# Loading whole 48 KB-a-row expert matrices into two adjacent ring units instead of in two halves

## The chip, the cores and the metric

The kernel runs on 1 core of one Trainium2 chip. The metric is the device time of one execution in microseconds (us). The engines of the core that matter here: TensorE (PE in the profile; its weight loads are PEld) multiplies, VectorE (DVE) and ScalarE (ACT) move results out of PSUM and do elementwise work, GpSimd (POOL) does some elementwise work and the indirect gathers, and SyncE (SP) issues nearly all plain transfers. The transfers of the core run on 16 DMA engines.

## The reference, cut to what matters

One encoder layer on 512 tokens of 2048 features, all in float32. A first stage mixes tokens (w_in, four mixers, w_out, norms). Then each token goes to 2 of 32 experts, and each expert is a gated MLP:

```python
def expert_block(args):
    xblk, e = args
    a = jax.nn.silu(xblk @ w_gate[e]) * (xblk @ w_up[e])
    return a @ w_down[e]
```

w_gate[e] and w_up[e] are 2048 x 768, w_down[e] is 768 x 2048, so each is 6 MB and the 32 experts together are 604 MB. The results are weighted, summed per token, added to x and normed.

## The kernel before

**Stages.** Up to about 560 us the kernel runs the first stage and the routing. Then it goes through the 32 experts in order, two experts (i, b = 0 and 1) making a pair that shares one gather of token rows. After the last expert come sums, the final norm and the stores.

**Units.** Each expert's weights are cut into six units ("tiles" in the code, `PARTS = 6`) of 3 MB: parts 0 and 1 are the two halves of w_gate, 2 and 3 of w_up, 4 and 5 of w_down. A half of w_gate is 8 of each partition's 16 rows, so 24 KB a partition; a half of w_down is 3 rows of 8 KB, again 24 KB. Tile n is part n mod 6 of expert n // 6; only the last twelve stand in another order (`TAIL`): parts 0 to 3 of expert 30, parts 0 to 3 of expert 31, then 4 and 5 of expert 30 (tiles 188 and 189), and last w_down of expert 31 (tiles 190 and 191), which comes by output columns in five smaller pieces (`LAST`).

**The ring.** The units land in places of 24 KB a partition: six for the first six tiles, of which the sixth is used once, then five (`RING = 5`) in turn (`slot_of`). The places lie scattered over the regions of SBUF between other arrays, some of them side by side, some not. `tile(n)` on SP issues the load of tile n (`weight`, L392 for parts 0 to 3, L394 for 4 and 5); each place has a semaphore `tile_landed`. TensorE raises `tile_used` by one after the last matmul on a tile. SP's loop waits for it before each load: from tile 11 on, tile n is issued when tile n-5 has been used; tiles 6 to 10 when tiles 0 to 4 have been used. Tile 4 is issued late, since its place holds a routing array until the first gather is through. SP issues in program order, so one wait holds back all that stands behind it.

**TensorE's order.** For expert e it runs `gate_up` on parts 0 to 3 (L1203, 16 matmuls into each half of the array, 32 in the rows), with the `combine` of the pair before (L1141) after two of them, then for even e the `plan` of the next pair (L1115), the transposes of the next token rows (L1126), the transposes of the activation (L1212), and `down` on parts 4 and 5 (L1221, 24 matmuls in the rows). At the end `down_early` (L1163) multiplies tiles 188 and 189, `down_last` (L1176) takes the five pieces as they land, and `sum_last` (L1152) adds rows up. Before each part, `landed(n)` waits for that tile's semaphore.

**Other transfers.** One gather of token rows for each pair of experts (POOL, L549) and the final norm's weights (L448, issued by SP behind tile 11) share the DMA engines.

Of the kernel before, what the change touches and what calls it, by code (L numbers as in the profile page):

```python
# [6 lines left out]
F32 = mybir.dt.float32  # L23
# [7 lines left out]
P = 128  # L31
T = 512
D = 2048
# [3 lines left out]
NT = T // P  # L37
KT = D // P
# [30 lines left out]
PARTS = 6  # L69
RING = 5  # L70
TILES = E * PARTS
PAIRS = E // 2
# [9 lines left out]
def added(c, t):  # L82
    return ADDS.index((c, t)) + 1


def nth_tile(n):
    return divmod(n, PARTS) if n < TILES - 2 * PARTS else TAIL[n - (TILES - 2 * PARTS)]
# [8 lines left out]
def build(nc, x, mix_norm, w_in, w_fourier, w_spatial, b_spatial, conv_w, w_pool, pool_scale, out_norm,  # L96
# [3 lines left out]
    with ctx:  # L100
        def sem(name):
            return ctx.enter_context(nc.semaphore(name))
# [5 lines left out]
        with ExitStack() as first:  # L108
            _, split_h, split_w0, split_w1 = [first.enter_context(nc.sbuf_tensor(f"split_{name}", [P, R], F32R))
                                              for name in ("x", "h", "w0", "w1")]  # L110
        regions = [ctx.enter_context(nc.sbuf_tensor(f"region_{name}", [P, n], F32))
                   for name, n in (("x", R), ("h", R), ("w0", R), ("w1", R), ("rest", 53200 - 4 * R))]
# [76 lines left out]
        asg = at(o, NT, 2, 3); o += NA * 3  # L189
        asg_split = split_w1[:, 31 * KB:31 * KB + NA * 6].rearrange("p (a b c) -> p a b c", a=NT, b=2)  # L190
        slot = at(o, NT, 2); o += NA
# [12 lines left out]
        aT_last = at(W1 + 24 * KB, HF // P, P)  # L204
        hg = at(H + 24 * KB, D)
        x2T = at(ZD, NT, 4, P)
# [3 lines left out]
        m_hi, m_lo = ([split_w0[:, o + c * D // 2:o + (c + 1) * D // 2] for c in (0, 1)] for o in (0, 8 * KB))  # L210
        back = [split_w0[:, o:o + T] for o in (16 * KB, 18 * KB)]
        final_row = at(W0 + 20 * KB, D)
        pick = split_w0[:, 28 * KB:32 * KB].rearrange("p (a b) -> p a b", a=NA)
        hTe = at(W1 + 24 * KB, KT, SLOTS)
        act = at(W1 + 28 * KB, HF)
        aT = at(W1 + 28 * KB + HF, HF // P, P)
        gained = at(RAWS, NT, FINAL)
        junk3 = [at(H + t * 4 * KB, HALF) for t in range(6)]
        junk4 = at(RAWS + 16 * KB, D)

        o = W1 + 24 * KB
        prod = at(o, NT, G, EG); o += NT * E
# [18 lines left out]
        over_v = at(o, E); o += E  # L241
        assert o <= Z, (o, Z)
        split_cmp = at(W0 + 24 * KB, E, NSPLIT)
        id_cmp = at(W0 + 26 * KB, OVER, E)
        zero32 = at(W0 + 25 * KB, E)

        def slot_of(n):
            return n if n <= RING else (n - RING - 1) % RING

# [12 lines left out]
        wu_v = w_up[0].rearrange("e (p k) n -> e p k n", k=KT)  # L262
        wdn_v = w_down[0].rearrange("e (q p k) n -> e q p k n", q=2, p=P)
        x_v = x[0].rearrange("(t p) n -> p t n", p=P)
# [11 lines left out]
        final_landed = sem("final_landed")  # L276
        tile_landed = [sem(f"tile_landed{s}") for s in range(RING + 1)]
        last_landed = [sem(f"last_landed{k}") for k in range(len(LAST))]
# [52 lines left out]
        def _(sp):  # L331
# [56 lines left out]
            def weight(expert, part, slot, landed):  # L388
                if part < 4:
                    src = (wg_v, wu_v)[part // 2]  # L390
                    q = part % 2
                    sp.dma_start(ring_gu[slot], src[expert, :, q * QK:(q + 1) * QK, :]).then_inc(landed, 16)  # L392
                else:
                    sp.dma_start(ring_down[slot], wdn_v[expert, part - 4]).then_inc(landed, 16)  # L394

            def tile(n):
                s = slot_of(n)
                weight(*nth_tile(n), s, tile_landed[s])

# [35 lines left out]

            for n in range(RING + 1, TILES):
                sp.wait_ge(tile_used, n - RING if n <= 2 * RING else n - RING + 1)
                if n >= TILES - 2:
                    for piece, (c, first, last) in enumerate(LAST):
                        if c == n - (TILES - 2):  # L440
                            q, k = first // DK, slice(first % DK, (last - 1) % DK + 1)
                            sp.dma_start(ring_last[slot_of(n)][:, first:last, :],
                                         wdn_v[E - 1, q, :, k, c * HALF:(c + 1) * HALF]).then_inc(last_landed[piece], 16)
                else:
                    tile(n)
                if n == 2 * RING + 1:
                    sp.wait_ge(over_ready, 1)
                    sp.dma_start(final_row, final_norm.rearrange("(a n) -> a n", a=1).to_broadcast([P, D]))\  # L448
                        .then_inc(final_landed, 16)

            n_over = sp.value_load(over_i[0:1, OVER:OVER + 1], min_val=0, max_val=OVER)
# [342 lines left out]
        def _(pe):  # L794
# [373 lines left out]
            def down_last(pieces):  # L1168
                for piece in pieces:
                    c, first, last = LAST[piece]  # L1170
                    pe.wait_ge(last_landed[piece], 16)
                    for k in range(first, last):
                        q, kk = divmod(k, DK)
                        for n in (0, 1):
                            g = 1 ^ n
                            mm = t_.matmul(ps[g * SLOTS:(g + 1) * SLOTS, c, :], aT_last[:, kk, q * SLOTS:(q + 1) * SLOTS],  # L1176
                                           ring_last[slot_of(TILES - 2 + c)][:, k, n * 512:(n + 1) * 512],
                                           start=(k == 0), stop=(k == 2 * DK - 1))
                    if last == 2 * DK:
                        mm.then_inc(last_down, 1)  # L1180
# [45 lines left out]
            def landed(n):  # L1226
                s = slot_of(n)
                pe.wait_ge(tile_landed[s], 16 if n <= RING else 16 * ((n - 1) // RING + 1))
                return s

# [605 lines left out]
```

## Time and profile before

| | us |
|---|---|
| median of 3 runs | 2021.51 |
| lowest and highest run | 2021.49, 2022.3 |
| span of the profiled execution | 2020.3 |
| TensorE busy | 1848.6 (92%) |
| VectorE, ScalarE, GpSimd busy | 594.9, 182.7, 249.7 |
| moved by DMA | 681.12 MB, 337 GB/s over the span |

The profile is of one execution; times in it are counted from the span's start. The "slices" cut the span in 40 equal parts and give the busy share of each in tenths. The DMA share of a stretch is the mean busy share of the 16 DMA engines; it can read a little over 1, since packets overlap. A packet is one contiguous piece that an engine moves.

### The profile page before, as it was taken

The page shows a single profiled execution, that of the slowest core. Times are in us where ns is not written, and L with a number is a line of the kernel's source. Part 1 is how long each engine was busy: PE and PEld are TensorE (multiplying, and loading weights), DVE is VectorE, ACT ScalarE, POOL GpSimd, SP SyncE. Part 2 cuts the span into 40 slices and gives each one's busy share as a digit, 9 for nine tenths or more (in the row PEclk, how much of TensorE's full clock was granted, in tenths as well). Part 3 has the DMA queues.
Part 4 walks back from the last instruction along what each step waited for, and adds up shares of the span by engine and source line. Part 5 has one row for each costly group of instructions (what it writes and reads, how often), then busy time and mean ns, then how long its engine had stood idle before and what let it go on. Part 6 is the DMA issues. An engine that isn't in the chain of part 4 may idle for free.

```text
span 2020.3 us, 20896 instructions
## 1 busy us (share of the span) xinstructions
PE 1848.6 (92%) x9414; PEld 1053.7 (52%) x9414; DVE 594.9 (29%) x839; ACT 182.7 (9%) x274; POOL 249.7 (12%) x100
## 2 busy tenths in 40 slices
PE   8999999999969999898988989989889989898896
PEld 7887878788844444344333434434344444433342
DVE  3221656621142223222222223222212312222224
ACT  4000110101110000000000010000001000000003
POOL 4333535434200000000000000000000000000001
PEclk9999999999979999999999999999999999999998
DMA  7222133443389999999999999999999999999995
GB/s 275 83 79 84 63 104 89 164 173 122 112 330 430 428 431 429 428 430 428 430 431 429 430 428 431 428 430 428 431 429 429 429 430 430 429 429 430 429 428 215
DMA packets 68746, 681.12 MB, mean 337 GB/s; under 512 B 10352, under 2 KB 13616, under 8 KB 42416
## 3 DMA queue, kind: packets, MB, share of 16 engines
q1 hardware_dynamic: 65792, 671.16, 79.7%
q0 software_dynamic: 2304, 8.39, 1.0%
q8 instruction: 76, 1.25, 0.3%
q10 hardware_dynamic: 560, 0.21, 0.0%
q14 instruction: 14, 0.11, 0.0%
HBM read 679.73 MB, written 8.39 MB: 341 GB/s over the span
## 4 chain that ended last, share of the span: by engine, by line
PE 54%; DMA 44%; DVE 1%; ACT 1%; issue 0%; SPq 0%; DVEq 0%; ACTq 0%
DMA region_rest<-in_w_gate 25%; PE banks L1203 20%; PE banks L814 15%; PE banks L1008 9%; DMA region_w<-in_w_gate 8%; DMA region_h<-in_w_gate 6%; PE banks L1141 3%; DMA region_rest<-in_w_up 3%; PE banks L1221 2%; DMA region_rest<-in_w_down 1%; PE banks L892 1%; PE banks L904 1%; PE banks L841 1%; DMA region_h<-x_rows,region_rest 1%; PE banks L1126 0%; PE banks L1039 0%
## 5 line engine op out<-in xcount | busy, mean ns | idle before, releaser
L1203 PE MATMUL banks<-region_rest,region_w 128*64 128x384 f32 x2464 | 423.9, 498 | 60.5 <-DMA region_rest<-in_w_gate 47.1
L1203 PEld LDWEIGHTS banks<-region_rest,region_w 128*64 128x64 f32 x2464 | 185.5, 139 | 290.5 <-issue 222.5
L1659 DVE TENSOR_TENSOR region_x<-banks,region_x 128x1024 f32<-128x1024 f32 x120 | 141.3, 1219 | 596.1 <-PE banks L1141 596.1
L814 PE MATMUL banks<-split_h,split_w 128*128 128x512 f32 x864 | 273.6, 394 | 0.5 <-DVE split_w L1311 0.5
L494 POOL TENSOR_TENSOR split_w<-region_rest,split_w 128x2048 fp32r<-128x2048 f32 x42 | 196.9, 4688 | 302.8 <-DVE split_w L1318 302.8
L1221 PE MATMUL banks<-region_rest,region_w 128*64 128x512 f32 x864 | 205.3, 630 | 17.9 <-DVE region_w L1685 12.3
L814 PEld LDWEIGHTS banks<-split_h,split_w 128*128 128x128 f32 x864 | 162.2, 188 | 35.1 <-issue 1.0
L549 POOL DMA_INDIRECT region_h<-x_rows,region_rest x16 | 16.0, 1002 | 1270.8 <-PE banks L1126 1259.7
L814 PE MATMUL banks<-split_w 128*128 128x512 f32 x432 | 168.2, 389 | 0.0
L1203 PE MATMUL banks<-region_w 128*64 128x384 f32 x832 | 144.8, 502 | 20.2 <-DMA region_w<-in_w_gate 17.7
L1008 PE MATMUL banks<-split_w,split_h 128*128 128x512 f32 x512 | 159.2, 392 | 0.0
L1203 PE MATMUL banks<-region_h,region_w 128*64 128x384 f32 x800 | 134.3, 488 | 15.6 <-DMA region_h<-in_w_gate 11.9
L1221 PEld LDWEIGHTS banks<-region_rest,region_w 128*64 128x64 f32 x864 | 62.4, 144 | 147.9 <-issue 116.6
L1665 DVE TENSOR_TENSOR split_w<-banks,split_w 64x1024 fp32r<-64x1024 f32 x60 | 73.2, 1220 | 184.6 <-ACT split_w L709 183.7
L1141 PE MATMUL banks<-split_w 128*128 128x512 f32 x480 | 126.7, 406 | 0.0
L1318 DVE CAST split_w<-region_rest 128x2048 fp32r<-128x2048 f32 x43 | 53.1, 1235 | 209.7 <-PE banks L814 118.5
L1203 PEld LDWEIGHTS banks<-region_w 128*64 128x64 f32 x832 | 62.9, 140 | 98.8 <-issue 79.9
L1141 PEld LDWEIGHTS banks<-split_w 128*128 128x128 f32 x480 | 85.4, 188 | 51.6 <-issue 35.9
L1008 PEld LDWEIGHTS banks<-split_w,split_h 128*128 128x128 f32 x512 | 95.4, 188 | 22.5 <-issue 3.1
L1203 PEld LDWEIGHTS banks<-region_h,region_w 128*64 128x64 f32 x800 | 58.6, 137 | 88.6 <-issue 68.1
L715 ACT ACTIVATE region_w<-banks,region_rest 128x384 f32<-128x384 f32 x32 | 18.6, 582 | 909.8 <-PE banks L1203 909.8
L1008 PE MATMUL banks<-split_w 128*128 128x512 f32 x256 | 99.7, 389 | 0.0
(236 smaller groups left out, 1257.2 us busy)
## 6 DMA issues: line engine op xcount, KB each, us to landing
region_rest<-in_w_gate SPq DMA_DIRECT2D x39, 3072.0 KB, 31.3
region_rest<-in_w_up SPq DMA_DIRECT2D x38, 3072.0 KB, 30.9
region_rest<-in_w_down SPq DMA_DIRECT2D x36, 3072.0 KB, 31.1
region_h<-in_w_up SPq DMA_DIRECT2D x13, 3072.0 KB, 29.9
region_w<-in_w_up SPq DMA_DIRECT2D x13, 3072.0 KB, 30.2
region_w<-in_w_down SPq DMA_DIRECT2D x13, 3072.0 KB, 31.1
region_w<-in_w_gate SPq DMA_DIRECT2D x13, 3072.0 KB, 30.9
region_h<-in_w_down SPq DMA_DIRECT2D x13, 3072.0 KB, 31.3
```

The costliest lines, as they stand in the source:

```text
L494: g.tensor_tensor(w_lo[u % 2], raw[u % RAW], w_hi[u % 2].bitcast(F32), ALU.subtract).then_inc(w_ready, 1)
L814: mm = t_.matmul(ps[:, 4 * (c % 2) + m, :], w[s][:, kk, cols_m], h[:, k, :], start=(k == 0 and w is w_hi and h is h_hi), stop=(k == KT - 1 ...
L841: mm = t_.matmul(ps[:, m, :], w[0][:, kk, m * P:(m + 1) * P], h[:, kk, :], start=(kk == 0 and w is w_hi and h is h_hi), stop=False)
L892: mm = t_.matmul(half, ab[:, s, h, c * HD:(c + 1) * HD], dft[:, c, s, :], start=(c == 0 and a == 0), stop=(c == 1 and a == 1))
L904: mm = t_.matmul(ps[:, m, :], wf[:, k, m * P:(m + 1) * P], fT[:, k, :], start=(k == 0), stop=(k == NH - 1))
L1008: mm = t_.matmul(ps[:, 4 * ((n + 1) % 2) + t, :], y[:, k, rows_t], w[s][:, kk, :], start=(k == 0 and y is y_hi and w is w_hi), stop=(k == ...
L1141: mm = t_.matmul(ps[:, 2 + 2 * c + n, :], back[c][:, t * P:(t + 1) * P], y[c][:, n * 512:(n + 1) * 512], start=(y is m_hi), stop=(y is m_lo))
L1203: mm = t_.matmul(ps[h * SLOTS:(h + 1) * SLOTS, u, 0:HF], hTe[:, k, :], ring_gu[slot][:, kk, h * HF:(h + 1) * HF], start=(k == 0), stop=(k ...
L1221: mm = t_.matmul(ps[g * SLOTS:(g + 1) * SLOTS, 6 + n, :], aT[:, kk, q * SLOTS:(q + 1) * SLOTS], ring_down[slot][:, kk, (2 * c + n) * 512:( ...
L1318: v.tensor_copy(w_hi[u % 2], raw[u % RAW]).then_inc(w_hi_ready, 1)
L1659: v.tensor_tensor(tile, ps[:, 2 + 2 * c:4 + 2 * c, :], tile, ALU.add).then_inc(comb_added, 1)
L1665: v.tensor_tensor(y_rows(m_lo, b, c), ps[g * SLOTS:(g + 1) * SLOTS, 6:8, :], y_rows(m_hi, b, c).bitcast(F32), ALU.subtract).then_inc(m_lo_ ...
```

## The change

Five ring units now lie one behind the other in memory (`ring_mem`, from 80 to 200 KB of each partition), and a sixth, for tile 5 alone, just below. `unit_of(n)` tells the unit of tile n, `held_by(n)` the tile that has to be used before it. Where both halves of a matrix fall into two neighbouring units (`whole(n)`), one transfer of 6 MB loads them (`two_tiles`); a half that would wrap from the last unit to the first is still loaded by itself. `LOADS` lists the loads: tiles 0 to 7 alone, then (8,9), (10,11), 12, 13, (14,15), (16,17), (18,19), (20,21), 22, 23 and so on, 73 pairs in all, the last of them (188,189). A pair is issued when the later of its two units' holders has been used, which is tile n-4 for the pair (n, n+1). Both tiles of a pair wait for the one semaphore of their load. The host packs w_down so that a partition's two 24 KB halves lie side by side. Arrays that stood between the old places move to other regions (hTe, act, aT, pick, back, the routing arrays); their instructions stay.

```diff
+def unit_of(n):
+    return (2, 4, 0, 1, 3, 5, 2)[n] if n <= RING + 1 else (n + 2) % RING
+
+def held_by(n):
+    return {6: 0, 7: 1, 8: 2, 9: 3, 10: 6, 11: 4}[n] if n < 12 else n - RING
+
+def whole(n):
+    return 2 * RING - 2 <= n < TILES - 2 and n % 2 == 0 and unit_of(n) < RING - 1
+
+LOADS = []
+for tile_n in range(TILES - 2):
+    if not (LOADS and len(LOADS[-1]) == 2 and LOADS[-1][1] == tile_n):
+        LOADS.append((tile_n, tile_n + 1) if whole(tile_n) else (tile_n,))
...
-        ring = [at(b, 24 * KB) for b in (Z, RAWS, H, W1, Z + 24 * KB, W0)]
+        ring = [ring_mem[:, b * KB:(b + 24) * KB] for b in (24, 48, 72, 96, 120, 0)]
...
+        ring_two = [ring_mem[:, b * KB:(b + 48) * KB] for b in (24, 48, 72, 96)]
...
+            def two_tiles(n):
+                expert, part = nth_tile(n)
+                sp.dma_start(ring_two[unit_of(n)], two_v[part // 2][expert]).then_inc(tile_landed[LOAD_OF[n] % LOADING], 16)
...
-            for n in range(RING + 1, TILES):
-                sp.wait_ge(tile_used, n - RING if n <= 2 * RING else n - RING + 1)
...
+            for loaded in LOADS[RING + 1:]:
+                sp.wait_ge(tile_used, max(held_by(n) for n in loaded) + 1)
+                if len(loaded) == 2:
+                    two_tiles(loaded[0])
                 else:
-                    tile(n)
-                if n == 2 * RING + 1:
+                    tile(loaded[0])
+                if loaded[-1] == 2 * RING + 1:
...
             def landed(n):
-                s = slot_of(n)
-                pe.wait_ge(tile_landed[s], 16 if n <= RING else 16 * ((n - 1) // RING + 1))
-                return s
+                d = LOAD_OF[n]
+                pe.wait_ge(tile_landed[d % LOADING], 16 * (d // LOADING + 1))
+                return unit_of(n)
...
+    by_half = np.asarray(inputs["w_down"])[0].reshape(E, 2, P, DK, D)
+    given["w_down"] = np.ascontiguousarray(by_half.transpose(0, 2, 1, 3, 4))
```

SP's queue at the start of the expert stage, before: tiles 6 and 7, 8, 9, 10 and 11, the final norm's weights, and tile 12. The figures behind a name are partitions x floats.

```order
L392 DMA region_rest<-in_w_gate 128x6144 [waits tile_used] x2
L392 DMA region_h<-in_w_up 128x6144 [waits tile_used]
L392 DMA region_w<-in_w_up 128x6144 [waits tile_used]
L394 DMA region_rest<-in_w_down 128x6144 [waits tile_used] x2
L448 DMA region_w<-in_final_norm 128x2048 [waits over_ready]
L392 DMA region_rest<-in_w_gate 128x6144 [waits tile_used]
```

The same place now: tiles 6 and 7, then (8,9), (10,11), the final norm's weights, 12 and 13, and (14,15).

```order
L400 DMA ring_units<-in_w_gate 128x6144 [waits tile_used] x2
L409 DMA ring_units<-in_w_up 128x12288 [waits tile_used]
L409 DMA ring_units<-in_w_down 128x12288 [waits tile_used]
L455 DMA region_h<-in_final_norm 128x2048 [waits over_ready]
L400 DMA ring_units<-in_w_gate 128x6144 [waits tile_used] x2
L409 DMA ring_units<-in_w_up 128x12288 [waits tile_used]
```

The loads of tiles 8 and 9 have become one, as have those of 10 and 11; each has one wait where there were two.

SP's queue at the end of the expert stage, before: tiles 185 to 189 and the five pieces of the last w_down.

```order
L392 DMA region_rest<-in_w_gate 128x6144 [waits tile_used]
L392 DMA region_rest<-in_w_up 128x6144 [waits tile_used] x2
L394 DMA region_h<-in_w_down 128x6144 [waits tile_used]
L394 DMA region_w<-in_w_down 128x6144 [waits tile_used]
L442 DMA region_rest<-in_w_down 128x3x1024 [waits tile_used]
L442 DMA region_rest<-in_w_down 128x3x1024
L442 DMA region_rest<-in_w_down 128x3x1024 [waits tile_used]
L442 DMA region_rest<-in_w_down 128x2x1024
L442 DMA region_rest<-in_w_down 128x1024
```

The same place now: (184,185), (186,187), (188,189) and the pieces.

```order
L409 DMA ring_units<-in_w_gate 128x12288 [waits tile_used]
L409 DMA ring_units<-in_w_up 128x12288 [waits tile_used]
L409 DMA ring_units<-in_w_down 128x12288 [waits tile_used]
L464 DMA ring_units<-in_w_down 128x3x1024 [waits tile_used]
L464 DMA ring_units<-in_w_down 128x3x1024
L464 DMA ring_units<-in_w_down 128x3x1024 [waits tile_used]
L464 DMA ring_units<-in_w_down 128x2x1024
L464 DMA ring_units<-in_w_down 128x1024
```

Tiles 188 and 189 come in one transfer; the pieces behind them are as they were. The rows of TensorE, VectorE, ScalarE and GpSimd are the same instructions in the same order as before, with other places in their operands and other semaphores for the same tiles.

## Rows read from the trace of the kernel before

**Rows 1.** The page: busy us, share of the span; busy tenths in 40 slices.
```profile
PE 1848.6 (92%) x9414; PEld 1053.7 (52%) x9414; DVE 594.9 (29%) x839; ACT 182.7 (9%) x274; POOL 249.7 (12%) x100
...
DMA  7222133443389999999999999999999999999995
```

**Rows 2.** The page: chain that ended last, by engine and by line.
```profile
PE 54%; DMA 44%; DVE 1%; ACT 1%; issue 0%; SPq 0%; DVEq 0%; ACTq 0%
DMA region_rest<-in_w_gate 25%; PE banks L1203 20%; PE banks L814 15%; PE banks L1008 9%; DMA region_w<-in_w_gate 8%; DMA region_h<-in_w_gate 6%; PE banks L1141 3%; DMA region_rest<-in_w_up 3%; PE banks L1221 2%; DMA region_rest<-in_w_down 1%; PE banks L892 1%; PE banks L904 1%; PE banks L841 1%; DMA region_h<-x_rows,region_rest 1%; PE banks L1126 0%; PE banks L1039 0%
```

**Rows 3.** Windows: length, busy of PE PEld DVE ACT POOL, PEclk, DMA share, GB/s.
```profile
628.00:636.00 8.00, 8.00 (x54) 3.53 (x52) 0.66 (x2) 0.00 (x0) 0.00 (x0) 1.00 1.00 430
...
800.00:1200.00 400.00, 353.46 (x1907) 163.47 (x1903) 100.78 (x148) 25.61 (x29) 3.96 (x4) 0.98 1.00 429
...
1239.00:1243.00 4.00, 3.94 (x14) 1.92 (x16) 0.00 (x0) 0.00 (x0) 0.00 (x0) 0.57 0.99 424
```

**Rows 4.** DMA view of 8:16, then 16:24, then 1240:1600 us.
```profile
DMA packets 1607, 3.08 MB, mean 386 GB/s; under 512 B 77, under 2 KB 109, under 8 KB 1607
...
DMA packets 2097, 2.98 MB, mean 373 GB/s; under 512 B 292, under 2 KB 1018, under 8 KB 2097
...
DMA packets 7539, 154.51 MB, mean 429 GB/s; under 512 B 1049, under 2 KB 1049, under 8 KB 1049
...
q1 hardware_dynamic: 6947, 151.83, 98.5%
...
region_rest<-in_w_down SPq DMA_DIRECT2D x12, 3072.0 KB, 30.7
region_rest<-in_w_gate SPq DMA_DIRECT2D x9, 3072.0 KB, 32.2
```

**Rows 5.** Issue to landing (us), issued at 540.3, 588.2, 597.7, 602.9, 613.2, 632.9; timeline rows.
```profile
region_rest<-in_w_gate SPq DMA_DIRECT2D x1, 3072.0 KB, 10.1
...
region_rest<-in_w_down SPq DMA_DIRECT2D x1, 3072.0 KB, 10.3
...
region_rest<-in_w_gate SPq DMA_DIRECT2D x1, 3072.0 KB, 11.3
...
region_rest<-in_w_gate SPq DMA_DIRECT2D x1, 3072.0 KB, 13.5
...
region_w<-in_w_up SPq DMA_DIRECT2D x1, 3072.0 KB, 18.4
...
region_rest<-in_w_down SPq DMA_DIRECT2D x1, 3072.0 KB, 13.2
...
622.62 10.64 SPq L394 DMA_DIRECT2D region_rest<-in_w_down  x2
...
651.47 10.09 PE L1221 MATMUL banks<-region_rest,region_w 128*64 128x512 f32 x46 [0.65 <-DVE region_w L1685]
```

**Rows 6.** Timeline of TensorE, steady rounds: start, us, line, operation [idle before <-releaser].
```profile
1214.99 5.38 PE L1203 MATMUL banks<-region_rest,region_w 128*64 128x384 f32 x32
...
1224.45 5.37 PE L1221 MATMUL banks<-region_h,region_w 128*64 128x512 f32 x24 [0.65 <-DVE region_w L1685]
...
1239.06 7.08 PE L1203 MATMUL banks<-region_rest,region_w 128*64 128x384 f32 x32 [2.07 <-DMA region_rest<-in_w_gate]
...
1248.10 5.38 PE L1203 MATMUL banks<-region_rest,region_w 128*64 128x384 f32 x32
```

**Rows 7.** Timeline of TensorE, end of the expert stage.
```profile
1958.91 10.54 PE L1203 MATMUL banks<-region_rest,region_w 128*64 128x384 f32 x64
...
1970.78 5.37 PE L1163 MATMUL banks<-region_h,region_w 128*64 128x512 f32 x24
1977.73 5.37 PE L1163 MATMUL banks<-region_w 128*64 128x512 f32 x24 [1.58 <-DMA region_w<-in_w_down]
...
1988.90 2.79 PE L1176 MATMUL banks<-region_rest,region_w 128*64 128x512 f32 x12 [0.65 <-DMA region_rest<-in_w_down]
```

**Rows 8.** Waits of the whole span: us in total, times, longest.
```profile
PE banks L1126 <- DMA region_h<-x_rows,region_rest: 11.7, 1, 11.7
```

More of the change, by code:

```diff
@@ L70 @@
 RING = 5
+LOADING = RING + 1
 TILES = E * PARTS
@@ L83, in added @@
     return ADDS.index((c, t)) + 1
+def unit_of(n):
[8 more added lines that the diff above has]
+        LOADS.append((tile_n, tile_n + 1) if whole(tile_n) else (tile_n,))
+LOAD_OF = {tile_n: d for d, tiles in enumerate(LOADS) for tile_n in tiles}
 def nth_tile(n):
@@ L110, in build @@
                                               for name in ("x", "h", "w0", "w1")]
+        with ExitStack() as second:
+            _, ring_mem = [second.enter_context(nc.sbuf_tensor(f"ring_{name}", [P, n], F32))
+                           for name, n in (("below", 56 * KB), ("units", 144 * KB))]
         regions = [ctx.enter_context(nc.sbuf_tensor(f"region_{name}", [P, n], F32))
@@ L210, in build @@
         m_hi, m_lo = ([split_w0[:, o + c * D // 2:o + (c + 1) * D // 2] for c in (0, 1)] for o in (0, 8 * KB))
[L211 to L216, printed above, removed]
+        back = [split_h[:, o:o + T] for o in (20 * KB, 22 * KB)]
+        final_row = at(H + 24 * KB, D)
+        pick = split_h[:, 16 * KB:20 * KB].rearrange("p (a b) -> p a b", a=NA)
+        hTe = at(H + 8 * KB, KT, SLOTS)
+        act = at(H + 12 * KB, HF)
+        aT = at(H + 12 * KB + HF, HF // P, P)
         gained = at(RAWS, NT, FINAL)
-        junk3 = [at(H + t * 4 * KB, HALF) for t in range(6)]
+        junk3 = [at(W1 + (8 + t * 4) * KB, HALF) for t in range(6)]
         junk4 = at(RAWS + 16 * KB, D)
-        o = W1 + 24 * KB
+        o = H + 8 * KB
         prod = at(o, NT, G, EG); o += NT * E
@@ L262, in build @@
         wu_v = w_up[0].rearrange("e (p k) n -> e p k n", k=KT)
-        wdn_v = w_down[0].rearrange("e (q p k) n -> e q p k n", q=2, p=P)
+        wdn_v = w_down.rearrange("e p q k n -> e q p k n")
+        two_v = [w.rearrange("e (p k) n -> e p (k n)", k=KT) for w in (w_gate[0], w_up[0])]
+        two_v.append(w_down.rearrange("e p q k n -> e p (q k n)"))
         x_v = x[0].rearrange("(t p) n -> p t n", p=P)
@@ L276, in build @@
         final_landed = sem("final_landed")
-        tile_landed = [sem(f"tile_landed{s}") for s in range(RING + 1)]
+        tile_landed = [sem(f"tile_landed{s}") for s in range(LOADING)]
         last_landed = [sem(f"last_landed{k}") for k in range(len(LAST))]
@@ L449, in _ @@
                         .then_inc(final_landed, 16)
+            for n in (TILES - 2, TILES - 1):
+                sp.wait_ge(tile_used, held_by(n) + 1)
+                for piece, (c, first, last) in enumerate(LAST):
+                    if c == n - (TILES - 2):
+                        for q in (0, 1):
+                            a, b = max(first, DK * q), min(last, DK * q + DK)
+                            if a < b:
+                                sp.dma_start(ring_last[unit_of(n)][:, a:b, :],
+                                             wdn_v[E - 1, q, :, a - DK * q:b - DK * q, c * HALF:(c + 1) * HALF])\
+                                    .then_inc(last_landed[piece], 16)
             n_over = sp.value_load(over_i[0:1, OVER:OVER + 1], min_val=0, max_val=OVER)
```

27 lines of the change are left out of this document (9 added, 18 removed).

## Prediction

> **What bounds the kernel now.** I read the page from the top. The first block and the slices say that TensorE is busy for 92% of the span and that the DMA engines are saturated from about slice 12 of 40 on [rows 1]. These are two candidates, and the mean does not choose between them. The chain of waits does: its DMA part is 44%, nearly all of it loads of expert weights [rows 2]. Read by stretches it is plain: from 800 to 1200 us, as in every stretch from 600 us to the tail, the DMA share is 1.00 at 429 GB/s while TensorE is busy for 353 of 400 us [rows 3]. So the expert stage ends when its bytes have arrived, and TensorE has about 12% of slack in it. Of the tail, from 1977 us on, TensorE is the longer one again: it starts on the last unit as that lands, and from then on it waits for a transfer only once, for 0.65 us [rows 7].
>
> So a change to the loads counts in three ways: by what a byte costs on the saturated engines, by any time in which the queue is empty (never made up, since the engines have no idle time later in which to do it), and by what TensorE still has to do when the last full unit lands.
>
> **Part one: fewer, longer packets.** The profile shows the price of a packet. From 8 to 16 us the engines are saturated with 2 KB rows: 1607 packets, 3.08 MB in 8 us of 16 engines, so 79.65 ns for a mean packet of 1917 bytes. From 1240 to 1600 us they are saturated with 24 KB rows: 7539 packets, 154.51 MB in 360 us, so 764.0 ns for 20,495 bytes [rows 4]. The difference, 684.4 ns for 18,578 bytes, is 0.03684 ns a byte; what is left of the 79.65 ns is 9.05 ns a packet. In the second stretch a unit is 128 rows of 24 KB plus one 4-byte completion on each of 16 engines: 151.83 MB are 6178 rows, 48.3 units, and the other 769 of 6947 packets are 48 times 16 [rows 4]. A merged pair has 8 packets of 48 KB and one completion per engine, where two units have 16 and two: 9 packets fewer, 81 ns of about 14,600. The load list has 73 pairs (first tiles 8, 10, 14, 16, 18, 20 and so on, four pairs and two single units in each ten tiles). The sum is 73 x 81 ns = **-5.9 us**. No row shows a 48 KB packet. From one side: if the hardware cuts such a row in two, only 73 completions are saved, -0.7 us. From the other: with 16 to 24 us as the short end (2097 packets, 2.98 MB, 61.04 ns for 1421 bytes [rows 4]) the same working gives 8.7 ns, -5.7 us. I take -5.9, since three saturated stretches of this kernel lie on one line; that it goes straight on to 48 KB is assumed. The Trainium skill ("DMA: Bandwidth & Descriptors", Where 436 GB/s comes from) puts the ceiling of the path at 435.2 GB/s, which is 1.3% over the 429 measured here; by it the 73 pairs could give back 14 us at the very most, and the sum would be some 8 us lower.
>
> The packed w_down changes only at which distance rows lie (48 KB in place of 24). Gate and up halves already lie so; a gate unit lands 32.2 us after its issue, a down unit 30.7 [rows 4], in a queue that moves both at one rate: the layout costs and gains nothing. 73 fewer issues on SP are free: ahead of each, SP waits for tile_used with four units still queued. Gathers of token rows share the engines and would wait behind longer packets; TensorE waits for a gather once in the whole span, for the first (11.7 us) [rows 8], which lands before any merged load is issued; the others are asked for a whole expert's work (40 us) ahead, which stays enough if each takes some 15 us more. The small arrays that move between regions are written and read by the same instructions in the same order.
>
> **Part two: the first round.** The ring starts full, TensorE opens it unit by unit, and the queue lives from hand to mouth. Before, tile 7 lands at 602.85 + 13.5 = 616.3 us, tile 9, issued at 613.2 when tile 3 is used, at 631.6. Tile 10 is issued at 622.62 when tile 4 is used, tile 11 at 622.62 + 10.64 - 0.33 = 632.9 when tile 6 is used (one SP row of two issues of 0.33 us), and lands at 646.1 [rows 5]: from 631.6 to 646.1 two units, 7.3 each, and the DMA share from 628 to 636 us is 1.00 [rows 3]. Now (8,9) wait for tile 3, 613.2 us, while tile 7 lands at 616.3: enough. They land at about 631.5. But (10,11) wait for tile 6, and TensorE works through tiles 4, 5 and 6 without a wait until 632.9 [rows 5], so nothing is queued from 631.5 until then. A single unit issued to an idle queue lands after 10.1 (540.3 us) or 10.3 us (588.2 us) [rows 5], where a queued one follows by 7.3. The pair thus lands at 632.9 + 10.3 + 7.2 = 650.4 us, against 646.1 before: **+4.3 us**, with 4.1 and 5.3 as bounds (10.1, and the 11.3 us of the unit issued at 597.7). TensorE does not notice: it gets to tile 10 at 651.47 [rows 5]. The shift stays all the same, because all later loads queue behind it.
>
> **Part three: the steady rounds.** A pair (n, n+1) is issued when tile n-4 is used; before, its first half left one tile earlier. The thinnest case is a pair that waits for the first down unit of an even expert, as (20,21) for tile 16. Let (14,15) land at T. TensorE then needs 9.0 us for a tile at the low clock with its combine (1239.06 to 1248.10), 9.5 for a tile, the plan, the transposes and the activation (1214.99 to 1224.45) and 5.3 for tile 16: 23.8 us [rows 6]. (16,17) land at T + 14.5, (18,19) at T + 29; for an unbroken stream the issue has to come 3.0 us (10.3 less 7.3) before, at T + 26. That leaves 2.2 us. I assumed the slower tile because of the row at 1239.06: 7.08 us instead of 5.38, the granted clock being 0.57 from 1239 to 1243 us, near the lower of its two levels (1.2 of 2.4 GHz), after a wait of 2.07 us [rows 3, 6], and waits will be longer where two halves land at once. So I cost this at nothing; the cover is thin.
>
> **Part four: the tail.** The last pair is (188,189). Before, 188 is multiplied at 1970.78 while 189 is on its way; 189 starts at 1977.73 as it lands. The first two pieces of the last matrix follow, the same 24 matmuls in number, and the third starts at 1988.90 after 0.65 us of waiting for it [rows 7]: 10.52 us for two steps, 5.26 each. Now both halves come with the landing of 189. TensorE starts 188 at that time, so the third piece begins at 1977.73 + 3 x 5.26 = 1993.5 instead of 1988.9: **+4.6 us** relative to the landings. All later work (pieces, sums, norm, stores) hangs on this chain and moves with it. Is TensorE free by then? (184,185) land four units, 29.2 us, ahead; 9.0 for 184 with its combine, 7.3 for 185 with its own (1.7 less), and 11.9 for 186, 187 and the activation (1958.91 to 1970.78) are 28.2 us [rows 6, 7], so just. Bounds: 4.6, and 6.3 if the clock drops once more (1.7 us).
>
> **Sum.** -5.9 + 4.3 + 4.6 = +3.0 us on the profiled 2020.3. The median of the runs, 2021.51, lies 1.2 us over the span; I add the sum to the median: **2024.5 us**. Its own range, from the bounds of the three terms, is -5.9 + 4.1 + 4.6 = +2.8 to -5.7 + 5.3 + 6.3 = +5.9: 2024.3 to 2027.4.
>
> **Rivals.**
> 1. The ring runs dry in steady rounds (slower). This decides at the 2.2 us of part three. Twelve pairs wait for the first down unit of an even expert; each microsecond beyond the margin costs one at each of them. With 2 us beyond it, 24 us: 2048. For it: the longer waits and the low clock. Against it: TensorE's work for two experts is about 80 us of 89, so that lateness does not build up. 10%.
> 2. The rows don't become 48 KB packets (the change doesn't do what it says on the engines): -0.7 + 4.3 + 4.6 = +8.2, 2029.7. Against it: 24 KB rows are single packets. 13%.
> 3. A hole that I count does not open. Without the first round's: -5.9 + 4.6 = -1.3, 2020.2; without the tail's: -5.9 + 4.3 = -1.6, 2019.9; without both: 2015.6. For it: TensorE is within 1 us of its own limit at the tail, and a landing that is read off the slowest of 16 engines can hide a short idle time of the others. Against it: the issue at 632.9 and the start of tile 188 are tied to single events of the rows. 10%, of which 4 for both.
> 4. A transfer has a fixed price that the queue does not hide: 10.3 less 7.3 us is 3.0, and 73 fewer would save 219 us, 1802. Against it: queued units land 7.3 us apart [rows 5], with the engines at 1.00. 1%. The Trainium skill ("DMA: Bandwidth & Descriptors", Anatomy of one DMA) gives each DMA a fixed cost of about 2.0 us; by that, 73 x 2.0 = 146 us would go. The trace disagrees for a queue that is never empty.
>
> **How the numbers follow.** The forecast has 66%. About 0.2%, 4 us, is what a measurement of this kernel can tell from no change. Of the forecast's 66%, 52 lie within 4 us and 13 above, where the upper bounds meet, and 1 is left for a gain that I don't see; of rival 3, 6 within and 4 faster; rivals 1 and 2 are slower, rival 4 faster. Faster 0.06, same 0.58, slower 0.36. The range takes in rival 2 and rival 3 with one hole; rival 1, both holes closed and rival 4 are left out (15%): 2019.5 to 2030.
>
> **What would show it.** Right: a DMA share below 0.9 in 631 to 636 us and a (10,11) pair landing near 650; units of a queued pair 14.5 us apart; 1.00 DMA share from 640 to 1950 us; in the tail two down units back to back and no wait before the third piece. Wrong: packets of 24 KB or less, a share of 0.95 in the steady rounds, waits of SP for tile_used that end after the last landing, or a tail that starts on 188 before 189 has landed.

## The result and the profile after

The changed kernel takes 2027.6 us (median of 9 runs, 2025.04 to 2030.36), the kernel before 2021.75 us in the same comparison (9 runs, 2021.45 to 2023.78). The ratio is 1.0031, with a 95% interval of 1.0022 to 1.0040: slower by 0.3%, some 6 us. The profiled execution of the changed kernel took 2027.6 us as well; its span is 2025.7 us.

The page after, first the busy line and the slices, then the chain by engine (to be held against [rows 1, 2]):

```profile
PE 1866.0 (92%) x9414; PEld 1071.6 (53%) x9414; DVE 595.3 (29%) x839; ACT 182.6 (9%) x274; POOL 249.7 (12%) x100
...
DMA  7222223443289999999999999999999999999995
...
PE 62%; DMA 36%; DVE 1%; ACT 1%; issue 0%; SPq 0%; DVEq 0%; ACTq 0%
```

TensorE does the same 9414 matmuls but is busy for 17 us longer, and the part of the chain that it holds has risen from 54% to 62%. The DMA slices look as saturated as before. The stretches show where they are not; columns as in [rows 3], PEclk, DMA share and GB/s being the last three:

```profile
628.50:632.50 4.00, 4.00 (x28) 1.75 (x26) 0.00 (x0) 0.00 (x0) 0.00 (x0) 1.00 0.50 160
...
800.00:1200.00 400.00, 364.28 (x1939) 170.84 (x1935) 100.75 (x148) 24.55 (x28) 3.95 (x4) 0.95 1.00 429
...
1153.00:1156.50 3.50, 3.50 (x20) 1.12 (x16) 0.00 (x0) 0.00 (x0) 0.00 (x0) 1.00 0.92 330
...
1977.00:1982.00 5.00, 4.41 (x14) 1.73 (x16) 0.00 (x0) 0.00 (x0) 0.00 (x0) 0.66 1.02 410
```

There is the hole at 630 us (160 GB/s, where [rows 3] had 430), a short stretch at 1153 us in which some of the engines have nothing to move (a dry stretch, 330 GB/s), and a lower granted clock of TensorE at the start of the tail. From 800 to 1200 us TensorE is busy for 364 us of 400, in place of 353, at a mean granted clock of 0.95 in place of 0.98.

**Three terms.** The first stage lasts a little differently in each profiled execution: tile 6, the first that the queue loads on TensorE's word, is issued at 597.69 us before and at 596.14 us after, and between 595.6 and 599.0 us in the profiles of this study, with no order in it. So the terms below are counted from there. "Stream" is the time from the issue of tile 6 to the landing of tile 189, "tail" from that landing to the end of the last matmul; both are read off SP's timeline, the issue view and TensorE's timeline.

| kernel | merged pairs | stream | tail | median us | ratio to before, 95% interval |
|---|---|---|---|---|---|
| before | 0 | 1380.0 | 26.2 | 2021.75 | |
| changed | 73 | 1381.3 | 32.3 | 2027.6 | 1.0031 [1.0022, 1.0040] |
| e1, all single, new ring | 0 | 1379.9 | 26.2 | 2020.66 | 0.9993 [0.9984, 1.0002] |
| e2, pairs of two 24 KB halves | 73 x 2 halves | 1386.4 | 30.6 | 2033.79 | 1.0056 [1.0042, 1.0070] |
| e3, last pair single | 72 | 1383.5 | 29.7 | 2026.96 | 1.0022 [1.0013, 1.0032] |
| e4, first two pairs single | 71 | 1377.5 | 32.3 | 2022.26 | 1.0001 [0.9992, 1.0010] |
| e5, tiles 184 to 189 single | 70 | 1383.5 | 27.1 | 2024.93 | 1.0017 [1.0008, 1.0026] |
| e6, e4 and e5 | 68 | 1375.7 | 28.8 | 2018.74 | 0.9985 [0.9976, 0.9995] |
| e7, e6 and four thin pairs | 64 | 1375.2 | 28.8 | 2018.58 | 0.9985 [0.9976, 0.9994] |
| e8, four thin pairs alone | 69 | 1379.4 | 31.9 | 2026.02 | 1.0023 [1.0013, 1.0033] |
| e9, tiles 172 to 189 single | 66 | 1381.2 | 26.5 | 2024.14 | 1.0013 [1.0004, 1.0022] |
| e10, e4 and e9 | 64 | 1375.0 | 27.0 | 2017.66 | 0.9981 [0.9972, 0.9990] |
| e11, e10 and three thin pairs | 61 | 1375.0 | 26.5 | 2016.97 | 0.9977 [0.9967, 0.9987] |

The thin pairs are those at whose places the changed kernel came nearest to an empty queue in steady rounds: (20,21), (80,81), (140,141), (176,177). The stream and tail are of one execution each and carry its chance; the ratios are of all runs, and their half width is about 2 us (2.8 for e2, which has five runs). Two ratios whose intervals overlap are not told apart by them. The kernels were timed in four batches, and each ratio is to the kernel before in the same batch, whose median was 2021.75, 2022.3 (e1 to e4), 2021.7 (e5 to e8) and 2021.5 us (e9 to e11). A difference of two medians from different batches, as used below, can be off by as much as these differ.

### The profile page after: what moved, and what is told of

Its sections match the earlier page's. It is cut to its first block, busy times and chain, and to the rows that moved or that the text cites. A ratio compares the mean times of both kernels' runs of the same rounds, so it can differ in the third digit from the quotient of the medians.

```text
span 2025.7 us, 20823 instructions
## 1 busy us (share of the span) xinstructions
PE 1866.0 (92%) x9414; PEld 1071.6 (53%) x9414; DVE 595.3 (29%) x839; ACT 182.6 (9%) x274; POOL 249.7 (12%) x100
## 4 chain that ended last, share of the span: by engine, by line
PE 62%; DMA 36%; DVE 1%; ACT 1%; issue 0%; SPq 0%; DVEq 0%; ACTq 0%
PE banks L1220 19%; DMA ring_units<-in_w_up 16%; PE banks L831 15%; DMA ring_units<-in_w_gate 11%; PE banks L1025 9%; PE banks L1238 9%; DMA ring_units<-in_w_down 9%; PE banks L1158 2%; PE banks L1143 2%; PE banks L909 1%; PE banks L921 1%; PE banks L858 1%; PE banks L1180 1%; PE banks L1132 1%; PE banks L1193 1%; DMA region_h<-x_rows,region_rest 1%
## 5 line engine op out<-in xcount | busy, mean ns | idle before, releaser
L1220 PE MATMUL banks<-ring_units,region_h 128*64 128x384 f32 x4096 | 706.8, 503 | 86.8 <-DMA ring_units<-in_w_gate 50.8
L1220 PEld LDWEIGHTS banks<-ring_units,region_h 128*64 128x64 f32 x4096 | 310.4, 141 | 469.3 <-issue 376.3
L1238 PE MATMUL banks<-ring_units,region_h 128*64 128x512 f32 x1440 | 351.7, 649 | 30.6 <-DMA ring_units<-in_w_down 17.5
L1238 PEld LDWEIGHTS banks<-ring_units,region_h 128*64 128x64 f32 x1440 | 116.6, 149 | 245.8 <-issue 218.2
L831 PE MATMUL banks<-split_w 128*128 128x512 f32 x432 | 168.2, 389 | 0.0
L1025 PE MATMUL banks<-split_w,split_h 128*128 128x512 f32 x512 | 159.1, 392 | 0.0
L1158 PE MATMUL banks<-split_w,split_h 128*128 128x512 f32 x480 | 126.7, 406 | 0.0
L1158 PEld LDWEIGHTS banks<-split_w,split_h 128*128 128x128 f32 x480 | 85.4, 188 | 51.6 <-issue 35.9
L1025 PEld LDWEIGHTS banks<-split_w,split_h 128*128 128x128 f32 x512 | 95.3, 188 | 22.4 <-issue 3.1
L732 ACT ACTIVATE region_h<-banks,region_rest 128x384 f32<-128x384 f32 x32 | 18.6, 582 | 920.0 <-PE banks L1220 920.0
L1025 PE MATMUL banks<-split_w 128*128 128x512 f32 x256 | 99.7, 389 | 0.0
L726 ACT ACTIVATE split_w<-banks 64x1024 fp32r<-64x1024 f32 x60 | 61.1, 1018 | 384.6 <-PE banks L1238 363.6
L1689 DVE SCALAR_TENSOR_TENSOR region_h<-banks,region_rest,region_h 128x384 f32<-128x384 f32 x32 | 19.8, 618 | 188.4 <-PE banks L1220 188.4
L1143 PE MATMUL banks<-region_rest,region_h 64*128 64x64 f32 x512 | 63.2, 275 | 11.6 <-DMA region_h<-x_rows,region_rest 11.6
```

Source lines behind the costliest of these rows:

```text
L726: a.activation(y_rows(m_hi, b, c), ps[g * SLOTS:(g + 1) * SLOTS, 6:8, :], ACT.Copy)\
L831: mm = t_.matmul(ps[:, 4 * (c % 2) + m, :], w[s][:, kk, cols_m], h[:, k, :], start=(k == 0 and w is w_hi and h is h_hi), stop=(k == KT - 1 ...
L1025: mm = t_.matmul(ps[:, 4 * ((n + 1) % 2) + t, :], y[:, k, rows_t], w[s][:, kk, :], start=(k == 0 and y is y_hi and w is w_hi), stop=(k == ...
L1143: mm = t_.transpose(ps[:, 2 + k // 8, c:c + SLOTS], by_k[:, k, :], ident[r, r])
L1158: mm = t_.matmul(ps[:, 2 + 2 * c + n, :], back[c][:, t * P:(t + 1) * P], y[c][:, n * 512:(n + 1) * 512], start=(y is m_hi), stop=(y is m_lo))
L1220: mm = t_.matmul(ps[h * SLOTS:(h + 1) * SLOTS, u, 0:HF], hTe[:, k, :], ring_gu[slot][:, kk, h * HF:(h + 1) * HF], start=(k == 0), stop=(k ...
```

## The experiments

**The new ring and the packed w_down alone.** All loads single; tile 11 is issued ahead of tile 10, since its unit comes free first.

```diff
 def whole(n):
-    return 2 * RING - 2 <= n < TILES - 2 and n % 2 == 0 and unit_of(n) < RING - 1
+    return False
...
+LOADS[10], LOADS[11] = LOADS[11], LOADS[10]
...
-                if loaded[-1] == 2 * RING + 1:
+                if loaded == (2 * RING,):
```

> All 190 units come alone (24 KB rows), in the new ring, with w_down packed; tile 11 is issued ahead of tile 10, so that each waits for its own unit only. Theory (packets, first-round hole, thin pair and tail, all tied to merged loads): the time of the kernel before, 2021.8 us, give or take 1; 65,800 packets on the SP queue, no hole at 631 us. Rival A (the new places or the packed w_down cost the time): 2026 to 2029, as the changed kernel has it.

Measured: 0.9993, not told apart from no change; stream and tail are those of the kernel before to 0.1 us. The places, the packed w_down and the moved small arrays cost nothing. Rival A is out, and the difference lies in the merging.

**Packet length alone.** Each pair as two transfers of 24 KB rows, issued together and waited for together.

```diff
             def two_tiles(n):
-                expert, part = nth_tile(n)
-                sp.dma_start(ring_two[unit_of(n)], two_v[part // 2][expert]).then_inc(tile_landed[LOAD_OF[n] % LOADING], 16)
+                for k in (n, n + 1):
+                    weight(*nth_tile(k), unit_of(k), tile_landed[LOAD_OF[n] % LOADING])
...
-                pe.wait_ge(tile_landed[d % LOADING], 16 * (d // LOADING + 1))
+                pe.wait_ge(tile_landed[d % LOADING], 16 * sum(len(LOADS[k]) for k in range(d % LOADING, d + 1, LOADING)))
```

> Every pair is issued at the same time, into the same units and waited for as one, but as two transfers of 24 KB rows. Only packet length and the number of transfers differ from the changed kernel. Theory: the merged rows save 0.077 us a pair, 73 pairs, so this is slower than the changed kernel by 5.6 us: 2033. Rival B (longer packets give nothing, the sum is made up of the holes alone): 2027.6. Rival C (48 KB packets cost something): below 2027.

Measured: 2033.79, 6.2 us over the changed kernel by the medians, 5.1 by the stream. Fewer and longer packets do what the sum said. The DMA view from 1240 to 1600 us, of the changed kernel and then of this one, counts them:

```profile
DMA packets 4801, 154.98 MB, mean 430 GB/s; under 512 B 742, under 2 KB 742, under 8 KB 742
```

```profile
DMA packets 7546, 154.59 MB, mean 429 GB/s; under 512 B 1050, under 2 KB 1050, under 8 KB 1050
```

360 us x 16 / 4801 is 1199.8 ns for a mean packet of 32,281 bytes; the line drawn through [rows 4] gives 32,281 x 0.03684 + 9.05 = 1198.3. So the line goes straight on to 48 KB. The packets themselves say the same: the trace of the changed kernel has 9344 packets of 49,152 bytes, which is 73 x 128, so no row is cut, and from 1240 to 1600 us their median is 1818 ns, where the line gives 1820; those of 24,576 bytes take 915, where it gives 914.

**The last pair.** `whole(n)` ends one pair earlier, so that 188 and 189 come singly.

```diff
-    return 2 * RING - 2 <= n < TILES - 2 and n % 2 == 0 and unit_of(n) < RING - 1
+    return 2 * RING - 2 <= n < TILES - 4 and n % 2 == 0 and unit_of(n) < RING - 1
```

> Only the last pair (188,189) comes as two single loads; the other 72 stay merged. Theory (the tail starts a unit late, 4.6 us, and at the low clock, 1.7 us more, as the profile after shows): 2027.6 - 6.2 = 2021.4; if the low clock stays, 2023. Rival D (the cost is spread over all rounds, the tail only shows it): 2027.5.

Measured: 2026.96; the theory of a tail that hangs on the last pair fell. TensorE's timeline shows why, first of the changed kernel, then of this one (columns as in [rows 6]):

```profile
1964.12 10.54 PE L1220 MATMUL banks<-ring_units,region_h 128*64 128x384 f32 x64
1975.47 0.59 PE L1229 MATMUL banks<-region_rest,region_h 128*128 128x128 f32 x3 [0.81 <-DVE region_h L1689]
1977.59 12.22 PE L1180 MATMUL banks<-ring_units,region_h 128*64 128x512 f32 x48 [1.53 <-DMA ring_units<-in_w_down]
1989.61 7.92 PE L1193 MATMUL banks<-ring_units,region_h 128*64 128x512 f32 x36
```

```profile
1950.86 7.07 PE L1220 MATMUL banks<-ring_units,region_h 128*64 128x384 f32 x32 [1.45 <-DMA ring_units<-in_w_gate]
...
1967.25 10.54 PE L1220 MATMUL banks<-ring_units,region_h 128*64 128x384 f32 x64
...
1979.11 10.52 PE L1180 MATMUL banks<-ring_units,region_h 128*64 128x512 f32 x48
1989.46 7.89 PE L1193 MATMUL banks<-ring_units,region_h 128*64 128x512 f32 x36
```

In the changed kernel both down units start with the landing of the last pair and run as one block of 48 matmuls; the clock falls there (0.66 from 1977 to 1982 us), so they take 12.22 us. In the experiment 188 was there in time, but TensorE was not: (184,185) had landed as one, TensorE took tile 184 at the low clock (7.07 us), and from its start at 1950.86 to the down units at 1979.11 are 28.2 us. So TensorE is nearly as late without the last pair: it starts 188 just 0.8 us before 189 lands, where in e1, with all loads single, it is 6.8 us before. Only the drop of the clock at 188 is gone.

The stream of this execution is 2.2 us longer than the changed kernel's, and 2.0 of them are there when (10,11) land. The row for tiles 4 and 5 shows the reason, first of the changed kernel, then of this one:

```profile
615.67 10.52 PE L1238 MATMUL banks<-ring_units,region_h 128*64 128x512 f32 x48 [0.65 <-DVE region_h L1702]
```

```profile
615.90 12.22 PE L1238 MATMUL banks<-ring_units,region_h 128*64 128x512 f32 x48 [0.65 <-DVE region_h L1702]
```

Here the clock fell (0.79 granted from 616 to 624 us), TensorE used tile 6 1.7 us later, and (10,11) left 36.9 us after tile 6 instead of 35.2. This edit does not touch that place; e4 and e5 have the slow row too (12.22 us each), e9 has the fast one (10.52).

**The first round.** Tiles 8 to 11 come singly, 11 ahead of 10 as in e1 (the line on `2 * RING + 1` changes as there).

```diff
-    return 2 * RING - 2 <= n < TILES - 2 and n % 2 == 0 and unit_of(n) < RING - 1
+    return 2 * RING + 4 <= n < TILES - 2 and n % 2 == 0 and unit_of(n) < RING - 1
...
+LOADS[10], LOADS[11] = LOADS[11], LOADS[10]
```

> Only (8,9) and (10,11) come as single loads, 11 ahead of 10 since its unit comes free first. Theory (the queue's hole of the first round, 5.2 us by the landing of tile 11, stays in the time): 2027.6 - 5.2 + 0.2 = 2022.6, DMA share 1.00 from 628 to 636 us. Rival E (the hole is made good later by the slack of the ring): 2027.7.

Measured: 2022.26, by the ratios 6 us less than the changed kernel, by the stream 3.8. The hole is gone from the same stretch:

```profile
628.50:632.50 4.00, 4.00 (x28) 1.85 (x26) 0.00 (x0) 0.00 (x0) 0.00 (x0) 1.00 1.00 430
```

The medians show its whole price, so its time does not come back elsewhere, and rival E is out. In the stream 1.4 us are missing, because this execution had the slow row at tiles 4 and 5.

**Six single tiles at the end.** `whole(n)` ends at `TILES - 8`.

> The run with only the last pair single left the tail as late as it was: there TensorE began 188 at once after the activation, late itself, since (184,185) had landed as one. New theory: the tail's cost belongs to the last three pairs together, since TensorE needs 28 us from 184 to 188 and the stream gives it 29. Here tiles 184 to 189 all come single, the other 70 pairs stay. Expected: the tail's 6 us go, 2027.6 - 6.1 + 0.3 = 2021.8; second down unit begun with its landing, third piece begun with a wait. Rival (the tail costs nothing by itself): 2027.5.

Measured: 2024.93. The tail fell by 5.2 us in the profile, but the medians by 2.7 only; the stream of this execution is 2.2 us longer than the changed kernel's, 1.4 of them at the landing of tile 11 already, after the hole and with the slow row at tiles 4 and 5. By the ratios this kernel is not told apart from the changed one. The signs expected of the tail did not show: both down units still run back to back (48 matmuls from 1975.81 us on), and the third piece is not waited for. The expectation was 3 us too low, so I asked what is left of the tail with the first round mended.

**First round and six tiles.** Both edits.

> Tiles 8 to 11 and 184 to 189 single, 68 pairs stay. Theory: only the packet gain (68 x 0.08 = -5.5 us) and what the thin pairs cost (+1 to 1.5) are left, so 2021.75 - 5.5 + 1.3 = 2017.5, faster than the kernel before. Rival (holes and tail hide one another): 2019.5 to 2022.

Measured: 2018.74, 0.15% faster than the kernel before, as the interval shows (0.9976 to 0.9995), but 1.2 us over the expectation. And the tail is still 28.8 us, and the reason stands in TensorE's timeline:

```profile
1916.43 12.24 PE L1221 MATMUL banks<-ring_units,region_h 128*64 128x384 f32 x64 [4.02 <-DMA ring_units<-in_w_gate]
...
1973.10 10.52 PE L1181 MATMUL banks<-ring_units,region_h 128*64 128x512 f32 x48
1983.45 7.89 PE L1194 MATMUL banks<-ring_units,region_h 128*64 128x512 f32 x36
```

At (180,181) TensorE waits 4.02 us, starts at the low clock, and from there to the end it never waits for a load again: it is late by that one pair for twelve tiles.

**The dry stretches.** To the last kernel `and n not in (20, 80, 140, 176)` is added in `whole`.

> As the run before, and tiles 20, 80, 140 and 176 and their second halves single as well: there the DMA share fell to about a half for 2 to 4 us in the profile after. Theory: these stretches cost the slowest of the 16 engines some 1.3 us at the first and little at the others, so 64 pairs give 2021.75 - 5.2 = 2016.5, 1.0 less than the run before, and no stretch below 0.93 from 600 us to the tail. Rival (only engines that are ahead run dry there, at no cost): 2017.8, slower by the 4 pairs' 0.3.

Measured: 2018.58, no difference that the intervals can show (0.16 us) and 2 us over the expectation; short dry stretches still occur, at other places (344 GB/s from 1893.5 to 1895.5 us). The same four pairs alone, in the changed kernel:

> The changed kernel with tiles 20, 80, 140 and 176 and their second halves single, 69 pairs; first round and tail as changed. Theory: 2027.6 - 1.3 + 0.3 = 2026.6. If each of the four dry stretches costs its full 2 to 4 us: 2019. If they cost nothing: 2027.9.

Measured: 2026.02, 1.6 us less by the medians, 1.9 by the stream; the ratios overlap. The size is near the expectation, but it is not shown beyond the intervals that these stretches cost something, and in the better kernel they cost nothing that can be seen. Of this run's 1.9 us, 1.4 are there when tile 21 has landed, so the first of the four places has nearly all of it.

**Eighteen single tiles at the end.** `whole(n)` ends at `TILES - 20`, so the last pair is (170,171).

> With tiles 184 to 189 single the tail kept 1 to 2.6 us: there TensorE waits 4.0 us for the pair (180,181), takes it at the low clock, and from then on to the end has no idle time in which to catch up. New theory: what the tail costs is TensorE's lateness after the last pair that it had to wait for. Here tiles 172 to 189 come single, 66 pairs stay, the first round as changed. Expected: TensorE waits for 189 and the third piece again (26.2 us from the landing of 189 to its last matmul, 32.3 in the changed kernel), so 2027.6 - 6.1 + 0.6 = 2022.1. Rival (the six single tiles had all that there is): 2025.3.

Measured: the tail is 26.5 us, within 0.3 us of the kernel before, and the waits are back:

```profile
1971.22 5.37 PE L1180 MATMUL banks<-ring_units,region_h 128*64 128x512 f32 x24
1978.48 5.37 PE L1180 MATMUL banks<-ring_units,region_h 128*64 128x512 f32 x24 [1.89 <-DMA ring_units<-in_w_down]
...
1989.97 2.79 PE L1193 MATMUL banks<-ring_units,region_h 128*64 128x512 f32 x12 [0.96 <-DMA ring_units<-in_w_down]
```

That is the picture of [rows 7]. The 5.7 us that the tail lost are TensorE's lateness. In time the kernel gained 3.5 us by the medians, not the expected 5.5, and the intervals of the two ratios just touch (1.0022); its profiled execution took 2022.87 us, 1.3 below its median. That the profile's tail of the changed kernel, with its drop of the clock, is above that of its other runs would explain it; no run here shows it.

**First round and eighteen tiles, and the same with three thin pairs single.**

> Tiles 8 to 11 and 172 to 189 single, 64 pairs stay. Theory (three terms that add): 2021.75 - 64 x 0.08 + 1 for the thin pairs = 2017.6 by the terms, and by the run with six single tiles at the end 2018.74 - 2.6 + 0.3 = 2016.4. Rival (the tail's rest is not TensorE's lateness): 2019.

> As the run before, with tiles 20, 80 and 140 and their second halves single as well, 61 pairs. Theory: within 0.5 us of the run before, since the 0.24 us of three pairs stand against the dry stretches, which cost the changed kernel 1.6 us (2026.02 for 2027.6) but the kernel with the first round single nothing (2018.58 for 2018.74). Rival (dry stretches cost at each place): 1 to 1.5 us faster than the run before.

Measured: 2017.66 and 2016.97. The first is what the terms gave (2017.6); the other way of reckoning, from e6, was 1.3 us too low. Both streams are 1375.0, 5.0 us shorter than with all loads single: 64 x 0.078, or 61 x 0.081. The two are not told apart, and neither is told apart from e6 and e7. But each is clear of e4, which has the same first round and the long tail (1.0001 [0.9992, 1.0010]): so the single tiles at the end, too, gain time in the runs. Each beats the kernel before, by 0.19% and 0.23%.

## Why the prediction was right or wrong

The forecast was 2024.5 us, +3.0, and no change as the likeliest outcome. Measured is +5.9 by the medians, slower beyond 0.2%. The time lies inside the range (2019.5 to 2030), but 0.2 us above the forecast's own range (2024.3 to 2027.4). The upper end of the range was there for rival 2, which did not happen, so that the time lies inside is in part luck. The mechanism was the one of the sum, and its steps came out as follows.

1. **Packets, -5.9.** Right. By the line through [rows 4] a merged pair saves 81 ns; the streams of e10 and e11 save 78 and 81, and splitting the rows again costs 5.1 to 6.2 us. Rivals 2 (rows that are cut again) and 4 (a fixed price for each transfer) are out. The 2.0 us that rival 4 takes from the Trainium skill ("DMA: Bandwidth & Descriptors", Anatomy of one DMA) are given there for transfers that GpSimd issues; SP issues these loads. The ceiling of 435.2 GB/s, quoted from the same page, is 1.4% over 429, not 1.3%, which would make 15 us of the 14; the sum used neither figure.

2. **First round, +4.3.** Right in kind and within its bounds (4.1 to 5.3), at the upper one. The two issues of the changed kernel, at 611.62 and 631.39 us, land as follows:

```profile
ring_units<-in_w_up SPq DMA_DIRECT2D x1, 6144.0 KB, 19.5
...
ring_units<-in_w_down SPq DMA_DIRECT2D x1, 6144.0 KB, 18.5
```

(10,11) land at 649.9 us, 53.7 after the issue of tile 6, where before tile 11 landed 48.5 after it: 5.2 us. The price of a transfer that meets an idle queue was the mis-sized part: 18.5 us for a pair, not 17.5 (18.2 to 18.8 in the executions with the hole). Where the halves land one by one, in e2, the first comes 9.9 us after its issue, about as priced, and the second 8.2 us after it, not 7.2; why is left open. The (8,9) pair, which I had called early enough, lands a microsecond late as well; that time vanishes in the larger hole behind it.

3. **Steady rounds, 0.** This step failed where I had called the cover thin. I gave TensorE 23.8 us from the landing of (14,15) to the issue of (20,21), and 26 were allowed. The timeline of the changed kernel, TensorE's rows and SP's issue:

```profile
681.53 6.93 PE L1220 MATMUL banks<-ring_units,region_h 128*64 128x384 f32 x32 [6.94 <-DMA ring_units<-in_w_up]
...
700.24 12.09 PE L1238 MATMUL banks<-ring_units,region_h 128*64 128x512 f32 x44 [0.65 <-DVE region_h L1702]
```

```profile
708.09 0.33 SPq L409 DMA_DIRECT2D ring_units<-in_w_up  x1
```

708.09 less 681.53 is 26.6 us. After a wait of 6.94 us I had allowed for one tile at the low clock; there was a second one, at the down units, so that tile 16 took 7.9 us, not 5.3. I had priced it by the row at 1224.45 [rows 6], another expert's. The same down units in the kernel before, tiles 16 and 17, were slow already, with no long wait ahead of them:

```profile
691.39 13.21 PE L1221 MATMUL banks<-region_rest,region_w 128*64 128x512 f32 x48 [0.65 <-DVE region_w L1685]
```

(20,21) were issued 3.4 us before (18,19) landed, which itself came 30.0 us after (14,15), not 29. By my cover of 3.0 us that was still in time. Yet they landed 15.9 us after (18,19), as the two issues at 688.50 and 708.09 show, not 14.5:

```profile
ring_units<-in_w_gate SPq DMA_DIRECT2D x1, 6144.0 KB, 23.0
...
ring_units<-in_w_up SPq DMA_DIRECT2D x1, 6144.0 KB, 19.3
```

So the cover was too short as well. Against before, the landing falls back by another 1.0 us, 1.3 if the packets' gain of four pairs is added.

(80,81) and (140,141) were issued as late, 3.6 and 3.1 us ahead, and some engines ran dry there for longer (for 3.5 us from 1153 us on, for 1 us from 708 us on), but they landed 14.5 us after the pair before them and lost nothing. The trace shows the difference: a load raises its semaphore in 16 steps and has landed with the last. From the first step to the last are 2.6 us for (18,19) and 2.8 for (20,21), but 6.3 for (78,79) and 1.7 for (80,81). At 1153 us the early engines ran dry and the late ones caught up; the last one, which decides, did not stop. All four thin places are among the twelve pairs of rival 1, so it has a germ of truth, but it never reached its price of 24 us.

4. **Tail, +4.6.** Right in kind, wrong in size and in place. It measured 6.1 in the profile (32.3 for 26.2 us), near the upper bound of 6.3 that I had set for one drop of the clock, which is what the row at 1977.59 shows. And it does not hang on the last pair alone. In the changed kernel TensorE was free 1.5 us before (188,189) landed, as "so just" had it; but without the last pair the pairs before make TensorE nearly as late (e3). With six single tiles 0.9 to 2.6 us of it were left (e5, e6); with eighteen, three experts' worth, 0.3 to 0.8 (e9 to e11).

The terms as measured in the profile: -73 x 0.077 = -5.6, +5.2, +1.3 and +6.1 are +7.0. The two profiles differ by +7.4 from the issue of tile 6 to the last matmul; the spans differ by 5.4, since the first stage of this execution was 1.55 us shorter and its end 0.4. So each of the terms that I put at their middle or at nothing came out near or over its upper bound. The steady rounds and the tail have a reason in common: **the low clock**, of which I had counted one tile in the one and only a bound in the other. The first round has none of it (granted clock 1.00 from 628 to 636 us); there the second half of the pair came late. That merging brings the low clock more often is seen over the whole stage: from 600 to 1975 us TensorE waits for a load for more than 1 us 51 times before, 3.6 us at most, and 37 times after, 6.9 at most; its clock is low for 75 us before and for 143 after. A long wait is not needed for it, as tile 16 before shows.

The signs that the prediction named held: a DMA share below 0.9 at 631 to 636 us (0.86), a landing near 650, packets longer than 24 KB, two down units back to back and no wait before the third piece. A share of 1.00 from 640 to 1950 us held for the mean, but not at the dry stretches. My chances were too sure: 13 of 100 for a forecast that meets its upper bounds, where one cause moves two of the terms together.

## What to carry to other kernels

Here a longer transfer saves 9 ns for each packet less, 5.6 us in all, in stretches in which the queue is full. Where the consumer frees the buffers one by one (the first round, 5.2 us) or must finish soon after the last landing (the tail, 6.1 us), merging cost about as much each time. So merge in the middle and load singly at both ends: the same change with 61 pairs instead of 73 runs at 0.9977 [0.9967, 0.9987] of the time before, where all 73 run at 1.0031. When a change makes waits rarer but longer, add the price of the clock's drop to every term in which TensorE then sits on the path, and take each tile's time from the row of that very tile in the trace before, not from another round's.

## What the runs showed of the hardware

For waits of 1.5 to 2 us the length did not tell whether the clock dropped. Before, TensorE waited 1.58 us for tile 189 and then took it at full speed, 5.37 us [rows 7]; the changed kernel's wait of 1.53 us at the same place was followed by the low clock, 12.22 us for two tiles instead of 10.5, and e10 took tile 189 like this after 1.97 us:

```profile
1965.02 5.37 PE L1181 MATMUL banks<-ring_units,region_h 128*64 128x512 f32 x24 [0.61 <-DMA ring_units<-in_w_down]
1972.36 7.07 PE L1181 MATMUL banks<-ring_units,region_h 128*64 128x512 f32 x24 [1.97 <-DMA ring_units<-in_w_down]
```

In e1 tile 184 ran at the low clock after a wait of 0.70 us:

```profile
1943.80 7.08 PE L1221 MATMUL banks<-ring_units,region_h 128*64 128x384 f32 x32 [0.70 <-DVE region_h L1703]
```

One line, 0.0368 ns a byte and 9 ns a packet, fits the saturated stretches of 2, 24 and 48 KB rows. The 16 steps in which a load lands drift apart while the queue is never empty: in the kernel before from 1.0 us at tile 5 to 12.5 us at tile 177. And the changed kernel's time spreads more from run to run than that of the kernel before (5.3 us against 2.3 in nine runs each). One source shows in the profiles: in those whose (10,11) come as a pair, the pair leaves 36.9 us after tile 6 where the clock falls at tiles 4 and 5, and 35.2 where it does not. Whether that is all of it is left open.
